# Expert units of 64 slots: the last up pieces placed between the two down halves of the last wide strip

## What was changed

In a unit of 64 slots the order of the last pieces becomes: gate of the last strip (4), first half of the last wide strip's down (4), up of the last strip (4), second half of that down (4), down of the last strip (4). They are fetched in this order. The first half of the wide strip's activation is turned before the gate pieces, the second in their middle. ScalarE's and VectorE's own work moves with them: VectorE's last product comes after the split of the first piece of the last down, and the last strip's activation is turned after two pieces of the second down half. Units of 128 slots keep their order.

```diff
--- before.py
+++ after.py
@@ -421,7 +421,7 @@
                 if c >= C_IN1:
                     fetch(c, sizes[c], src)
 
-            def expert(e, more, c0=C_MOE):
+            def expert(e, more, narrow=False, c0=C_MOE):
 
                 gate, up = (w.rearrange("e (j k p) n -> j e p k n", j=4, p=P) for w in (we_gate1, we_up1))
                 small = [w.rearrange("e (j k p) n -> j e p k n", j=2, p=P) for w in (we_gate1, we_up1)]
@@ -446,18 +446,22 @@
                     down_rows(c0 + 16, 2 * i, m)
                     down_rows(c0 + 18, 2 * i + 1, m)
                 c = c0 + SMALL
-                for w in small:
+                for n, w in enumerate(small):
                     for j in range(2):
                         src = w[j, here, :, :, (NF - 1) * FC:NF * FC].rearrange("a p k n -> (a p) k n")
                         fetch(c, UP, src, more)
                         c += 1
-                for n, f in enumerate((NF - 3, NF - 2, NF - 1)):
+                    if narrow:
+                        down_rows(c, NF - 3 + n, more)
+                        c += 2
+                for n, f in enumerate((NF - 1,) if narrow else (NF - 3, NF - 2, NF - 1)):
                     down_rows(c + 2 * n, f, more)
 
             expert(0, 0)
             sp.wait_ge(sem("order_known"), 1)
             for u in range(1, NE):
-                expert(sp.value_load(order_i[0:1, u:u + 1], min_val=0, max_val=NE - 1), FFN_CHUNKS * u)
+                expert(sp.value_load(order_i[0:1, u:u + 1], min_val=0, max_val=NE - 1), FFN_CHUNKS * u,
+                       u in NARROW_UNITS)
 
             sp.wait_ge(sem("units_known"), 1)
 
@@ -1200,8 +1204,10 @@
                     if k % 4 == 3:
                         last.then_inc(sem("gather_psum"), 1)
 
-            def e_in(c, which, more):
+            def e_in(c, which, more, inside=None):
                 for j in range(4):
+                    if inside and j == 2:
+                        inside()
                     pe.wait_ge(lo_ready, 2 * c + j + 1 + 2 * more)
                     w = [split_piece(x, c + j // 2, UP, j % 2) for x in wS]
                     for i in range(2):
@@ -1279,10 +1285,10 @@
                         last = product(j, half)
                     last.then_inc(piece_used, 1)
 
-            def e_down(c, more, t, start, narrow, inside=None):
+            def e_down(c, more, t, start, narrow, inside=None, blocks=range(2 * FB), at=FB):
                 terms = down_terms(narrow)
-                for j in range(2 * FB):
-                    if inside and j == FB:
+                for j in blocks:
+                    if inside and j == at:
                         inside()
                     if j % FB == 0:
                         pe.wait_ge(sem("eaT_ready"), t + j // FB + 1)
@@ -1333,17 +1339,24 @@
                     e_step(i, False)
                 n, t, c = n0 + NF - 3, t0 + NF - 3, C_MOE + SMALL
                 pe.wait_ge(sem("esilu_done"), n + 2)
-                e_in(c, 0, more)
-                e_turn(n, t, 0)
-                e_in(c + 2, 1, more)
-                e_turn(n + 1, t + 1, 1)
 
                 def next_turned():
                     e_turn_halves(n0 + NF - 1)
                     if not last:
                         gathered_turned(u + 1)
 
-                e_down(c + 4, more, t, False, narrow, inside=next_turned)
+                if narrow:
+                    e_turn(n, t, 0)
+                    e_in(c, 0, more, inside=lambda: e_turn(n + 1, t + 1, 1))
+                    e_down(c + 2, more, t, False, True, blocks=range(FB))
+                    e_in(c + 4, 1, more)
+                    e_down(c + 4, more, t, False, True, inside=next_turned, blocks=range(FB, 2 * FB), at=FB + 2)
+                else:
+                    e_in(c, 0, more)
+                    e_turn(n, t, 0)
+                    e_in(c + 2, 1, more)
+                    e_turn(n + 1, t + 1, 1)
+                    e_down(c + 4, more, t, False, False, inside=next_turned)
                 e_down_end(c + 8, more, u, last, narrow)
                 if last:
                     back(u - (NE - 1))
@@ -1875,14 +1888,22 @@
                     e_silu(C_MOE + 12, m, n0 + 2 * i + 2, 2)
                     pieces(29, 33, m, lp)
                     e_high(t0 + 2 * i + 1, 1, narrow)
-                    pieces(33, 48, m, lp)
+                    pieces(33, 45 if narrow and i == WIDE - 2 else 48, m, lp)
                 p, n, t = 2 * SMALL, n0 + NF - 3, t0 + NF - 3
-                pieces(p + 8, p + 9)
-                e_high(t, 0, narrow)
-                e_silu(C_MOE + SMALL + 2, more, n + 2, 1)
-                pieces(p + 9, p + 14)
-                e_high(t + 1, 1, narrow)
-                pieces(p + 14, p + 18)
+                if narrow:
+                    e_high(t, 0, True)
+                    pieces(p + 5, p + 8)
+                    e_high(t + 1, 1, True)
+                    pieces(p + 8, p + 9)
+                    e_silu(C_MOE + SMALL + 2, more, n + 2, 1)
+                    pieces(p + 9, p + 18)
+                else:
+                    pieces(p + 8, p + 9)
+                    e_high(t, 0, False)
+                    e_silu(C_MOE + SMALL + 2, more, n + 2, 1)
+                    pieces(p + 9, p + 14)
+                    e_high(t + 1, 1, False)
+                    pieces(p + 14, p + 18)
                 for b in range(2):
                     act.wait_ge(sem("eaT_half_psum"), 2 * u + b + 1)
                     high_part(2 * b, 2, B[(6, 7)[b]], narrow).then_inc(sem("eaT_half_hi"), 1)
@@ -2738,16 +2759,22 @@
                     e_low(t0 + 2 * i + 1, 1, narrow)
                     pieces(33, 37, m)
                     e_product(C_MOE + 16, m, n0 + 2 * i + 2, 2)
-                    pieces(37, 48, m)
+                    pieces(37, 46 if narrow and i == WIDE - 2 else 48, m)
                     if not last and i == 0:
                         dve.wait_ge(sem("slots_kept"), u + 1)
                         slots(u + 1)
                 p, n, t = 2 * SMALL, n0 + NF - 3, t0 + NF - 3
                 e_low(t, 0, narrow)
-                pieces(p + 8, p + 13)
-                e_product(C_MOE + SMALL + 4, more, n + 2, 1)
-                e_low(t + 1, 1, narrow)
-                pieces(p + 13, p + 17)
+                if narrow:
+                    pieces(p + 6, p + 9)
+                    e_low(t + 1, 1, True)
+                    pieces(p + 9, p + 17)
+                    e_product(C_MOE + SMALL + 6, more, n + 2, 1)
+                else:
+                    pieces(p + 8, p + 13)
+                    e_product(C_MOE + SMALL + 4, more, n + 2, 1)
+                    e_low(t + 1, 1, False)
+                    pieces(p + 13, p + 17)
                 for b in range(2):
                     dve.wait_ge(sem("eaT_half_hi"), 2 * u + b + 1)
                     low_part(2 * b, 2, B[(6, 7)[b]], narrow).then_inc(sem("eaT_half"), 1)
```

## The computation

```python
def swiglu(x, w_gate, w_up, w_down):
    return (jax.nn.silu(x @ w_gate) * (x @ w_up)) @ w_down

def moe_swiglu(xn, w_router, we_gate, we_up, we_down):
    logits = (xn @ w_router).astype(jnp.float32)
    top_v, top_i = lax.top_k(logits, TOP_K)
    top_w = jax.nn.softmax(top_v, axis=-1)
    gates = jnp.sum(jax.nn.one_hot(top_i, N_EXPERTS, dtype=jnp.float32) * top_w[..., None], axis=-2)
    y = jnp.zeros_like(xn)
    for e in range(N_EXPERTS):
        y = y + gates[..., e:e + 1].astype(xn.dtype) * swiglu(xn, we_gate[e], we_up[e], we_down[e])
    return y
```

## Where the time went without the edit

| | |
|---|---|
| time, median of 3 runs | 1417.36 us (1414.38 to 1417.64) |
| the profiled execution | 1416.98 us, span 1415.3 us |
| TensorE (PE) busy | 1394.1 us, 99% |
| VectorE (DVE) busy | 1185.8 us, 84% |
| ScalarE (ACT) busy | 1037.8 us, 73% |
| HBM | 433.54 MB read, 312 GB/s over the span |
| DVE splits `w_lo` (L1961) | 832, 951.4 us, 1195 ns each |
| ACT splits `w_hi` (L1404) | 832, 835.0 us, 1043 ns each |

### Profiler output for the unedited kernel

How to read it: one execution, slowest core, us unless ns; L and a number is a source line. 1 busy time by engine, 2 the same in 40 slices (tenths; PEclk the granted TensorE clock), 3 DMA queues, 4 the chain that set the end, 5 groups by cost and what they waited for, 6 DMA issues and landing times.

```text
span 1415.3 us, 18879 instructions
## 1 busy us (share of the span) xinstructions
PE 1394.1 (99%) x6747; PEld 1162.7 (82%) x6747; DVE 1185.8 (84%) x1545; ACT 1037.8 (73%) x1367; POOL 80.2 (6%) x108
## 2 busy tenths in 40 slices
PE   8999999999999999999999999999999999999997
PEld 8998888888897878888878888878888887888885
DVE  6968655545589699999999989999998999998997
ACT  6666544444479587888887788888788888878885
POOL 1000000000010100000040000012001002000000
PEclk9999999999999999999999999999999999999999
DMA  8554465555262599999999999999999999999995
GB/s 289 181 194 149 175 212 178 183 193 188 60 229 77 194 349 398 377 365 393 402 403 404 402 356 407 391 407 399 407 397 367 390 402 399 408 399 341 410 404 231
DMA packets 143064, 442.61 MB, mean 313 GB/s; under 512 B 8862, under 2 KB 20476, under 8 KB 142972
## 3 DMA queue, kind: packets, MB, share of 16 engines
q1 hardware_dynamic: 139772, 429.89, 80.4%
q0 software_dynamic: 3168, 11.54, 2.8%
q10 hardware_dynamic: 32, 0.01, 0.0%
HBM read 433.54 MB, written 7.86 MB: 312 GB/s over the span
## 4 chain that ended last, share of the span: by engine, by line
PE 85%; DVE 11%; ACT 2%; DMA 1%; issue 1%; SPq 0%; DVEq 0%; ACTq 0%
PE bank L591 81%; DVE w_lo L1961 8%; PE bank L1235 1%; DMA raw<-in_w_mem_kv_dram 1%; DVE qkT L2084 1%; DVE xT_lo L2644 1%; ACT w_hi L1404 0%; DVE act_f L2685 0%; PE bank L936 0%; PE bank L603 0%; DVE aT_hi L2695 0%; ACT xr L1539 0%; PE bank L1199 0%; PE bank L1038 0%; DVE xT_lo L2005 0%
## 5 line engine op out<-in xcount | busy, mean ns | idle before, releaser
L1961 DVE TENSOR_TENSOR w_lo<-raw,w_hi 128x1024 fp32r<-128x1024 f32 (+2 forms) x832 | 951.4, 1195 | 130.5 <-ACT w_hi L1404 125.7
L1404 ACT ACTIVATE w_hi<-raw 128x1024 fp32r<-128x1024 f32 (+2 forms) x832 | 835.0, 1043 | 223.4 <-PE bank L591 185.1
L591 PE MATMUL bank<-w_hi,xT_hi 128*128 128x512 f32 (+3 forms) x1358 | 527.2, 388 | 3.6 <-DVE w_lo L1961 1.6
L591 PE MATMUL bank<-w_hi,xT_lo 128*128 128x512 f32 (+3 forms) x1358 | 520.6, 383 | 0.0
L591 PE MATMUL bank<-w_lo,xT_hi 128*128 128x512 f32 (+3 forms) x1358 | 519.9, 383 | 0.0
L591 PEld LDWEIGHTS bank<-w_hi,xT_hi 128*128 128x128 f32 x1358 | 255.2, 188 | 53.7 <-issue 4.7
L591 PEld LDWEIGHTS bank<-w_hi,xT_lo 128*128 128x128 f32 x1358 | 254.9, 188 | 49.1
L591 PEld LDWEIGHTS bank<-w_lo,xT_hi 128*128 128x128 f32 x1358 | 255.3, 188 | 46.2
L591 PE MATMUL bank<-w_hi,aT_hi 128*128 128x512 f32 x544 | 218.8, 402 | 6.3 <-DVE w_lo L1961 6.2
L591 PE MATMUL bank<-w_lo,aT_hi 128*128 128x512 f32 x544 | 215.6, 396 | 0.0
L591 PEld LDWEIGHTS bank<-w_hi,aT_hi 128*128 128x128 f32 x544 | 102.8, 189 | 34.4 <-issue 6.9
(11 more groups left out here) (391 smaller groups left out, 766.0 us busy)
## 6 DMA issues: line engine op xcount, KB each, us to landing
raw<-in_we_gate_dram SPq DMA_DIRECT2D x112, 1024.0 KB, 8.8
raw<-in_we_up_dram SPq DMA_DIRECT2D x112, 1024.0 KB, 9.6
raw<-in_we_down_dram SPq DMA_DIRECT2D x112, 1024.0 KB, 9.8
raw<-in_w_gate_dram SPq DMA_DIRECT2D x14, 1024.0 KB, 5.0
raw<-in_w_up_dram SPq DMA_DIRECT2D x14, 1024.0 KB, 5.0
raw<-in_w_down_dram SPq DMA_DIRECT2D x14, 1024.0 KB, 4.8
raw<-in_w_in_dram SPq DMA_DIRECT2D x16, 768.0 KB, 5.9
raw<-in_w_out_dram SPq DMA_DIRECT2D x8, 1024.0 KB, 5.9
```

The costliest lines, as they stand in the source:

```text
L591: return pe.matmul(o, a, b, start=start, stop=stop, skip_group_check=True, **kw)
L1404: act.activation(split_piece(w_hi, c, shape, half), raw_piece(c, shape, half), ACT.Copy).then_inc(hi_ready, 1)
L1961: dve.tensor_tensor(split_piece(w_lo, c, shape, half), raw_piece(c, shape, half), F(split_piece(w_hi, c, shape, half)), ALU.subtract).then ...
```

## Expected

The prediction took VectorE's splitting to set the pace at the end of the 64-slot units; 3 x 1.4 + 1.0 = 5.2 us, of which 4.6 was taken, gave 1422.0 us, 0.3% slower, range 1417.5 to 1426.0.

## On the chip

Change in run time: +0.82%.

The kernel after takes 1427.03 us (median of 6 runs, 1425.22 to 1428.0), the kernel before beside it 1416.64 us: a ratio of 1.0082, 95% interval 1.0071 to 1.0092, so 0.8% slower. The spans of the two profiled executions are 1415.3 and 1424.6 us. Both traces have the same 18879 instructions, and DVE is busy for 1185.8 and 1187.2 us: what is added is idle time.

What follows compares the result with a forecast made beforehand.

Steps and rivals of the forecast that it cites:

- The side: Whole kernel: slower rather than faster; slower by over 0.3% had chance 0.52, within 0.3% 0.42, faster by over 0.3% 0.06.
- The sum: Ends of the four 64-slot units: 3 x 1.4 + 1.0 = 5.2 us of added time, of which 4.6 was taken.
- VectorE's idle time ahead of the low halves: End of each 64-slot unit: VectorE idles for first transposes, high half and handovers after the late product, estimated 1.0 us.
- the late gathered rows: After the last product: ScalarE's gathered rows start late and hold VectorE's by 0.4 us in three units with a successor.
- VectorE has no idle time to win back: End of the 64-slot units: in any piece order VectorE finishes the same work at about 711.2 us.
- The strongest rival: 64-slot units: up pieces lengthen the splits' lead, removing four 1.3 us waits, 1412 us; faster by over 0.3% had 0.06.

## Review

### Why the prediction was wrong

**The side was right, the size was not.** The forecast was 1422.0 us, at most 1426.0, 0.3% slower; the measured time is 1427.03 us, 0.8% slower. The sum held two costs of a late last product, VectorE's idle time ahead of the low halves and the late gathered rows, and it missed the largest cost.

**The main cause is TensorE's wait for bank 2, which the sum did not have.** The second half of the wide strip's activation is turned into the bank in which the first half lies, and may start only when VectorE has read that for its low part. Before, the two turns were 5.9 us apart (697.62 and 703.53 us on the timeline), with four up pieces between them, and the low part at 699.63 us came in time. The change puts two gate pieces between them, and VectorE's low part still behind nine splits in a row. The kernel before, the two turns and VectorE's low part of the first:

```profile
697.62 0.60 PE L1235 MATMUL bank<-ident,act_f 128*128 128x128 f32 x4
...
703.53 0.60 PE L1235 MATMUL bank<-ident,act_f 128*128 128x128 f32 x4
```

```profile
699.63 0.41 DVE L2695 TENSOR_TENSOR aT_hi<-bank,aT_hi 128x256 fp32r<-128x256 f32 x1
```

In the kernel after TensorE was ready at about 694.0 us (start of the last matmul at 693.65, 0.39 long), the low part ran from 695.89 to 696.30, and the turn began at 696.45: 2.41 us of idle time, and 2.41 or 2.42 us in each of the four units. With that turn put into bank 7, and nothing else changed, the loss fell from 0.82% (0.71 to 0.92) to 0.22% (0.11 to 0.34). TensorE still stood for 3.01 us in the first unit of that run (3.49 in the kernel after), but later, while VectorE was working; the wait for bank 2 was dear because it stopped VectorE. Whether VectorE's low part, put ahead of some of the nine splits, would do as much as the other bank was not run.

The Trainium skill, "PSUM — Partial Sum Buffer", section "Summary: rules for kernel authors", says to target a different bank where PSUM is read while matmuls run, with a semaphore guard by bank. Here the turn's own input was ready and only the bank was not, and the run with bank 7 agrees.

**The step that failed: "VectorE has no idle time to win back: whatever order the pieces come in, it finishes the same set of splits, low parts and the product at about 711.2 us".** The first half is true of the kernel before. The second assumed that VectorE would always find work. It takes its pieces from ScalarE, and ScalarE needs buffers that TensorE frees, six in all; so TensorE, which had no idle time but 1.3 us, can starve it. The product was finished at 712.88 us (712.13 and 0.75), although this unit began 1.5 us earlier than before: 3.1 us later than by that step, of which 2.91 are the gaps of 2.56 and 0.35 us. An engine without idle time sets the pace only as long as the buffers ahead of it hold; the prediction did not follow the semaphores of the moved transpose.

**The late product.** The prediction gave it 1.0 us of VectorE's time in each unit, for transpose, high half and the handovers; it was 0.84 us in all four. This mechanism and its size held. The further 0.4 us for the gathered rows of the next unit was nothing: VectorE began on them at 715.28 us, as its split before them ended.

**The clock was not in the sum.** In the first and third narrow unit the granted clock fell behind the wait, to between 0.54 and 0.61 in stretches of two microseconds, and VectorE's gap was 2.5 instead of 1.1 us. With 18 transposes of no use in the wait, VectorE's gap was 1.02 or 1.03 us in all four units, the stretches with the first and the third unit were 1.57 and 1.56 us shorter, and the kernel took 1423.47 us, 0.53% slower than before, where the change alone was 0.82% slower. This is a part of what the other bank gave back and does not come on top of it. The Trainium skill, "TensorE: Matmul & The Clock Gate", section "Why this matters for your kernels", warns of idle gaps between bursts of matmuls that bring the clock down. The waits here are shorter than the gaps it warns of, and the measurement decides: waits of 2.41 and 2.42 us brought it down in two of four cases and left it alone in the other two.

**The other side.** The strongest rival was that the up pieces would give the splits a longer lead over TensorE, for 1412 us; this did not come. With the second turn in bank 7 and the last product three splits sooner the kernel took 1419.71 us, 0.29% slower than before: VectorE then waited 0.75 us (0.61 in the next unit) for the up pieces, which the new order puts later. So a part of the cost is left with both repairs made, and it is the smaller one. What stays open is whether any place for the product would bring the new order level with the old one.

### What to carry to other kernels

When a transpose or an evacuation is moved forward, look up every semaphore that it waits for, the free bank as well as the data, and put the reader that frees it forward by as much, or use another bank; of these two only the other bank was run here. An engine that is busy all the time in the trace is the pace only while its input ring is fed; ask whether the change makes the engine that frees the ring stop. To relieve a busy engine by making its dependent work sooner helps only if its operands are there: with the product three splits sooner and the wait for the bank left in, the kernel went from 0.8% to 1.4% slower. And keep in the sum what the clock does: a new wait of some 2 us of TensorE cost here not only what it stopped, but about 1.5 us more each time that the clock fell behind it.

### What the runs showed of the hardware

The clock of TensorE does not answer to the same wait in the same way each time: four waits of 2.41 to 2.42 us in one execution, two with the granted clock at 0.54 to 0.61 behind them and two with 1.00. With the last product three splits sooner and the wait for bank 2 left in, it fell behind all four waits of 2.41 us, and behind three of 2.09 to 2.10 us as well. The kernel before had one such fall in its third narrow unit, to 0.58 behind a wait of 2.10 us, and none behind its waits of 1.35 us in the first two. The length of the wait does not settle it alone: with the second turn in bank 7 the clock fell behind a wait of 3.01 us and stayed at 1.00 behind one of 2.60 us. What else decides stays open.

What a fall costs can be read in two ways: the first and the second pair, equal before (228.83 us), differ by 1.47 us in the kernel after, and where useless transposes kept TensorE busy 1.57 and 1.56 us came back, beside 0.07 and 0.34 in the stretches without a fall. It reaches the total here because TensorE's slow matmuls free the split buffers late, and VectorE, which has no idle time to spare, waits for them. Each of these figures is from one profiled execution of each kernel.
